# Modulation pieces placed in the mixers' state steps, expert rows loaded singly, and neighbourhood jobs started before the last values

### What is the reference?

```python
for l in range(2):
    h = h + 0.5 * swiglu_ffn(rmsnorm(h, ffn1_norm[l]), ...)
    p = rmsnorm(h, mix_norm[l]) @ w_mix_in[l]
    y = concatenate([short_conv_mixer(p_conv, ...), hgrn2_mixer(p_hg, ...), rwkv7_mixer(p_rw, ...)])
    h = h + y @ w_mix_out[l]
    h = h + memory_cross_attention(...)
    h = h + 0.5 * swiglu_ffn(rmsnorm(h, ffn2_norm[l]), ...)
```

```python
sa = einsum('bhij,bhj->bhi', state, a_t)
state = state * w_t + sa * b_t + v_t * k_t
y_t = einsum('bhij,bhj->bhi', state, r_t)
```

```python
mod = silu(c) @ w_mod[l] + b_mod[l]          # 1024 -> 6144, and the same for c_ctx
h = x * (1 + sc1) + sh1
y = mixer_ab(h, ...) if l == 0 else mixer_na(h, ...)   # grouped / neighbourhood attention
x = layer_norm(ALPHA * x + g1 * y)
ff = moe_ffn(x * (1 + sc2) + sh2, ...)       # 64 experts, the best 8 of each token, and a shared one
x = layer_norm(ALPHA * x + g2 * ff)
```

### Which lines change?

It has three parts. (1) After each step of the inverse 0.889 pieces become due instead of 1.334, so 16 pieces (10 to 25) stand in it; the next eight, 26 to 33, go into the state steps, two behind u0 and two behind u1 of each. ACT's share of them stands ahead of its casts of `mo`. The three `keep_busy` products of c1 are gone. (2) The neighbourhood's jobs start behind `na v0`, and `na v1` is made inside the pipeline at its third turn. (3) The gathers of tk 0 become one load of 512 KB for each of the eight rows, each with its own semaphore, and whoever uses a row waits for that row.

```diff
@@ weave
-                fill(1.334)
+                fill(0.889)
@@ pe_mixer, state_step
                     ins.then_inc(*pe.mark("ps", "u0", l, c, g))
+                do_fill(2)
...
                     ins.then_inc(*pe.mark("ps", "u1", l, c, g))
+                do_fill(2)
                 if c == 0:
...
                     ps = take(pe, "y", l, c, g)
-                    keep_busy(pe, ps, c)
@@ act_mixer
             def tail(level):
                 for _ in range(3):
                     level()
+                do_fill(4)
                 act_cast(act, mo, QUARTERS[0::3], "left", "attended", l, 1)
                 level()
+                do_fill(4)
                 act_cast(act, mo, QUARTERS[1:3], "left", "hgrn out", l, 1)
                 act_cast(act, mo + 1, QUARTERS, "left", "hgrn out", l, 1)
                 act_fill(act, l, fill.rest())
@@ Attention.run
                 for i in range(nj + 3):
+                    beside(i)
                     if i + 1 < nj:
                         scores(i + 1)
@@ neighbourhood, pe_mixer_na (the same on DVE and ACT)
-                             [("left", "na v1", 2), ("left", "na v1", 3)])
+                             [("left", "na v0", 2), ("left", "na v0", 3)])
...
-            for n in range(2):
-                pe_token_major(pe, f"na v{n}", key, ((2048 + 512 * n, 4),), uh)
-            pe_attention(pe, neighbourhood())
+            pe_token_major(pe, "na v0", key, ((2048, 4),), uh)
+
+            def second_values(i):
+                if i == 2:
+                    pe_token_major(pe, "na v1", key, ((2560, 4),), uh)
+
+            pe_attention(pe, neighbourhood(), second_values)
@@ sp_combine
+                if tk == 0:
+                    for k in range(4):
+                        sp.e.dma_start(GB(l, i).v(1024 * k, 1024), rows8[:, 4 * hf + k, :]).then_inc(
+                            *sp.first_rows[4 * hf + k].mark("first row", l, 4 * hf + k))
+                    return
@@ beside sp_combine
+        def row_loaded(eng, l, tk, k):
+            if tk == 0:
+                eng.wait_ge(*at("first row", l, k))
+            else:
+                eng.wait_ge(*at("pairs", l, 2 * tk + k // 4))
@@ dve_combine, summed
-                dve.wait_ge(*at("pairs", l, 2 * tk))
+                row_loaded(dve, l, tk, 0)
...
                 for k in range(1, 4):
+                    row_loaded(dve, l, tk, k)
```

More of the change, by code:

```diff
@@ L285, in build @@
         pairs_loaded = [semaphore(f"pairs_loaded{i}") for i in range(3)]
+        first_rows = [semaphore(f"first_rows{i}") for i in range(8)]
         SEC = {}
@@ L1690, in cols, with run @@
                 return small[:, o:o + 1], small[:, o + 1:o + 2], small[:, o + 2:o + 3]
-            def run(self, scores, normalise, exps, values, turn):
+            def run(self, scores, normalise, exps, values, turn, beside):
                 nj = len(self.jobs)
@@ L1708, in nothing, with pe_attention @@
             pass
-        def pe_attention(pe, A):
+        def pe_attention(pe, A, beside=nothing):
             def scores(i):
@@ L1736, in values, with dve_attention @@
                 ins.then_inc(*pe.mark("ps", A.name, "o", i))
-            A.run(scores, nothing, nothing, values, turn)
-        def dve_attention(dve, A):
+            A.run(scores, nothing, nothing, values, turn, beside)
+        def dve_attention(dve, A, beside=nothing):
             def normalise(i):
@@ L1773, in values, with act_attention @@
                     dve.next.tensor_copy(o, bank(A.name, "o", i)[:, col(m)]).then_inc(*dve.mark("left", A.name, "o", i))
-            A.run(nothing, normalise, exps, values, nothing)
+            A.run(nothing, normalise, exps, values, nothing, beside)
             dve.here("attended", A.name)
-        def act_attention(act, A):
+        def act_attention(act, A, beside=nothing):
             def exps(i):
@@ L1805, in normalise @@
                     act.next.activation(A.p(i), A.p(i), ACT.Copy, bias=0.0, scale=sm).then_inc(*act.mark("p", A.name, i))
-            A.run(nothing, normalise, exps, nothing, turn)
+            A.run(nothing, normalise, exps, nothing, turn, beside)
         XQ, XK, XO, XV = Reg(12288, 2048), Reg(14336, 2048), Reg(16384, 2048), Reg(18432, 2048)
@@ L2456, in dve_mixer_na, with values_out @@
                     dve.next.tensor_copy(NK.v(512 * m, 512), bank("na k", m)[:, :]).then_inc(*dve.mark("left", "na k", m))
-            for n in range(2):
+            def values_out(n):
                 dve_weights(dve, 4 * KT)
@@ L2461, in dve_mixer_na, with second_values @@
                     dve.next.tensor_copy(NV.v(1024 * i + 512 * n, 512), bank(f"na v{n}", i)[:, :]).then_inc(*dve.mark("left", f"na v{n}", i))
-            dve_attention(dve, neighbourhood())
+            def second_values(i):
+                if i == 2:
+                    values_out(1)
+            values_out(0)
+            dve_attention(dve, neighbourhood(), second_values)
             uh = na_halves()
@@ L2484, in act_mixer_na, with second_values @@
                     act.next.copy(NV.v(1024 * i + 512 * n, 512), bank(f"na v{n}", i)[:, :]).then_inc(*act.mark("left", f"na v{n}", i))
-            act_attention(act, neighbourhood())
+            def second_values(i):
+                if i == 2:
+                    values_out(1)
+            values_out(0)
+            act_attention(act, neighbourhood(), second_values)
             act.here("act", "na attended")
@@ L3163, in products @@
                         for k in ks:
-                            pe.wait_ge(*at("pairs", l, 2 * tk + 1))
+                            row_loaded(pe, l, tk, 4 + k)
                             pe.wait_ge(*at("diagonals", l, tk))
@@ L3427, in sp_program @@
             sp.pairs = [Arrival(s, at) for s in pairs_loaded]
+            sp.first_rows = [Arrival(s, at) for s in first_rows]
             sp.e.dma_start(PT_[:, :], params).then_inc(par_loaded, 16)
@@ L3453, in build @@
         sp_pairs.pairs = [Arrival(s, at) for s in pairs_loaded]
+        sp_pairs.first_rows = [Arrival(s, at) for s in first_rows]
         for l in range(2):
```

2 lines of the change are left out of this document (1 added, 1 removed).

### Where does the old version spend its time?

The page is one execution under the profiler, slowest core; times in us unless marked ns, Lnnn a source line. Parts: engine busy times, 40 slices in busy tenths (PEclk is TensorE's granted clock), DMA queues, the critical chain, the costliest instruction groups (busy, mean ns, idle before and its releaser), DMA issues.

```text
span 3591.9 us, 55026 instructions
## 1 busy us (share of the span) xinstructions
PE 3402.5 (95%) x21968; PEld 2856.1 (80%) x21968; DVE 2823.8 (79%) x3225; ACT 1553.2 (43%) x2135; POOL 665.3 (19%) x437
## 2 busy tenths in 40 slices
PE   8998899999997999999899999999899899999997
PEld 8996689999995789997556777777687777777776
DVE  8877777888877677976668888888674688888885
ACT  1013323000023223011334888888431458888883
POOL 0001100101002000101002444443100024444430
PEclk9999999999998899999999999999999999999999
DMA  6545333555545344541025999999752269999994
GB/s 238 185 169 212 142 130 141 188 188 185 187 155 206 118 153 153 188 165 71 10 108 204 380 378 371 370 370 378 277 199 106 83 248 349 349 354 346 343 350 156
DMA packets 119857, 799.47 MB, mean 223 GB/s; under 512 B 33824, under 2 KB 35872, under 8 KB 49440
## 3 DMA queue, kind: packets, MB, share of 16 engines
q1 hardware_dynamic: 78480, 735.14, 54.9%
q0 software_dynamic: 39024, 59.61, 4.6%
q10 hardware_dynamic: 2080, 1.05, 0.1%
HBM read 808.77 MB, written 71.83 MB: 245 GB/s over the span
## 4 chain that ended last, share of the span: by engine, by line
PE 80%; DVE 14%; ACT 3%; DMA 1%; issue 1%; DVEq 0%; POOL 0%; ACTq 0%; SPq 0%; POOLq 0%
PE ps L452 76%; PE ps L471 4%; DVE ring_r L399 2%; DMA arena<-yd_dram 1%; DVE ring_r L398 1%; DVE ring_r L417 1%; DVE ring L1385 1%; DVE arena L2332 1%; DVE arena L1258 0%; DVE ring L1305 0%; DVE arena L1236 0%; ACT arena L1498 0%; DVE arena L1243 0%; DVE mrow L2114 0%; ACT arena L1798 0%
## 5 line engine op out<-in xcount | busy, mean ns | idle before, releaser
L452 PE MATMUL ps<-arena_r,ring_r 128*128 128x256 f32 (+1 forms) x9776 | 1278.6, 289 | 37.3 <-DVE ring_r L399 15.7
L452 PEld LDWEIGHTS ps<-arena_r,ring_r 128*128 128x128 f32 x9776 | 1217.2, 190 | 73.9 <-DVE ring_r L399 15.9
L452 PE MATMUL ps<-ring_r,arena_r 128*128 128x512 f32 (+1 forms) x2906 | 804.5, 391 | 1.3 <-DVE arena_r L2201 0.9
L452 PEld LDWEIGHTS ps<-ring_r,arena_r 128*128 128x128 f32 x2906 | 527.1, 188 | 113.0 <-DVE arena_r L2201 1.3
L452 PE MATMUL ps<-arena_hi,arena_r 128*128 128x512 f32 x1540 | 507.7, 397 | 4.7 <-DVE ring_r L2918 4.7
L399 DVE TENSOR_TENSOR ring_r<-ring,ring_r 128x4096 fp32r<-128x4096 f32 (+2 forms) x104 | 445.4, 4283 | 3.6
L3034 POOL DMA_INDIRECT yd_dram<-arena,small x129 | 229.6, 1780 | 725.8 <-PE ps L471 643.2
L452 PEld LDWEIGHTS ps<-arena_hi,arena_r 128*128 128x128 f32 x1540 | 290.1, 188 | 69.4 <-DVE ring_r L2918 5.1
L2893 DVE TENSOR_TENSOR ring_r<-ring,ring_r 128x2048 fp32r<-128x2048 f32 x130 | 298.0, 2292 | 22.8 <-ACT ring_r L2957 15.7
L2893 DVE TENSOR_TENSOR ring_r<-ring,arena_hi 128x2048 fp32r<-128x2048 f32 x128 | 293.4, 2292 | 24.4 <-ACT arena_hi L2957 17.6
L3026 POOL DMA_INDIRECT arena<-xd_dram,small x129 | 272.8, 2115 | 152.2 <-DVE arena L2714 62.5
(11 more groups left out here) (350 smaller groups left out, 3545.5 us busy)
## 6 DMA issues: line engine op xcount, KB each, us to landing
ring<-wexp_dram SPq DMA_DIRECT2D x387, 1024.0 KB, 8.0
ring<-stream_dram SPq DMA_DIRECT2D x143, 2048.0 KB, 7.8
ring<-yd_dram SPq DMA_DIRECT2D x7, 2048.0 KB, 11.8
arena<-yd_dram SPq DMA_DIRECT2D x5, 2048.0 KB, 7.3
xd_dram<-arena POOLq DMA_DIRECT2D x6, 512.0 KB, 5.9
consts_sb<-consts_dram SPq DMA_DIRECT2D x1, 2242.0 KB, 16.0
arena<-xd_dram,small POOLq DMA_INDIRECT x129, 10.2
yd_dram<-arena,small POOLq DMA_INDIRECT x129, 9.0
```

What stands on the lines that cost most here:

```text
L452: return pe.e.matmul(ps, lhsT=lhsT, rhs=rhs, start=start, stop=stop, skip_group_check=True)
```

### What were the times without the change?

| what | value |
|---|---|
| median of 3 runs | 3590.26 us (3584.14 to 3594.81) |
| the profiled execution's own time | 3595.76 us |
| its span in the profile | 3591.9 us |
| PE busy | 3402.5 us (95%) |
| DVE busy | 2823.8 us (79%) |
| ACT busy | 1553.2 us (43%) |
| mean granted clock of PE | 0.972 of full |

### What happened to the run time?

Slower: a run takes 1.3% more time than it did.

The change made the kernel slower. Its median is 3641.69 us (four runs, 3640.48 to 3643.75) against 3592.53 us of the kernel before on the same chip (four runs, 3584.14 to 3602.45): a ratio of 1.013, 95% interval 1.0109 to 1.0152, or +49 us where +32 was forecast. The profiled execution has a span of 3642.0 us, 50.1 more than before.

The account below looks back on a forecast made before the run. PE, busy 95% of the span, was taken to bound the kernel. State steps +43, inverse -7, neighbourhood -2.2 and rows -1.5 gave +32 on 3590.3, so 3622 us; own range 3606 to 3631, eight in ten 3601 to 3645.

Parts of the forecast that it names:

- third rival: More is lost: rows one behind the other (+22), or the inverse loses clock; up to 3644, chance 0.10.
- The release of n = 9 starts the load of `mo`, and the state waits for it: State steps: the load is issued only behind piece 29, after u1; issue and landing take 7.9 us.
- first rival: Not slower: the load of `mo` is not bound to the release of n = 9; -9, 3582, chance 0.04.
- c0: First state step, end of u0 to the state: 16.8 us at full clock (+13.7 in layer 0), 20.4 at half.
- c1: Second state step, end of u0 to y: 8.5 us at full clock (+5.3 in layer 0), 11.4 at half.
- y: End of the state steps, y to its last copy: 6.2 us at full clock (-1.4 in layer 0), 7.7 at half.
- The clock: State steps of both layers: +27 at full clock throughout, +51 at mostly half; +43 taken.
- The inverse: Five half-products and three folds leave it per layer: about 3.5 us back per layer, -7 in all, bounds 0 and -15.5.
- second rival: The inverse was PE's and the clock holds: all 15.5 come back on +27; +7, 3598, chance 0.12.
- The neighbourhood: Scores ahead of `na v1`, first reciprocal right behind it: -2.2 us, bounds +3.5 and -5.7.
- The rows: Single-row loads of tk 0: -0.75 us per layer, -1.5 in all; third gather's wait unchanged, fourth gather starts earlier.
- far bound: Row loads of tk 0 do not overlap, eight in a row take 28 us: +11 per layer.

Follow-up runs that it names:

- e3: The change, but pieces 26 to 29 stay in the inverse and only 30 to 33 (n = 10) go into the state steps; 3588.58 us, ratio 0.9988.
- e5: The change, but ACT's copies of the sums of n = 9 and n = 10 stand behind the casts of `mo`; 3635.99 us, ratio 1.0108.
- e1: The kernel before with the first part of the change alone (pieces moved, no `keep_busy` products); 3644.0 us, ratio 1.0132.
- e10: The change with only pieces 30 to 33 in the state steps, ACT's copy behind the casts, idle products in the tail's gaps; 3593.04 us, ratio 0.9988.
- e2: The kernel before with the neighbourhood's order and the single rows alone, mixers as before; 3597.44 us, ratio 1.0003.
- e4: The change, but DVE's low parts of the first output chunk stand behind its copies of u1 and y; 3610.1 us, ratio 1.0039.
- e8: The kernel before without the three idle products ahead of y in c1; 3596.07 us, ratio 0.9996.
- e7: The kernel before with the neighbourhood's order, the single rows and idle products in the gaps of the mixers' tail; 3578.63 us, ratio 0.9954.
- e6: The change with idle products on PE in the waits of the mixers' tail; 3624.7 us, ratio 1.0092.

### Why was the prediction right, and where it was off?

The direction, the mechanism and the 8-in-10 range held. The forecast's own range (3606 to 3631) did not: the time lies 11 us above it and 20 above the forecast. It lies where the third rival has its number (up to 3644), but neither cause of that rival came: the rows did overlap, and the inverse lost no clock (granted 0.90 before and after in layer 0, 0.88 and 0.90 in layer 1). That the wide range held is thus partly luck: it was stretched for other reasons than the one that came. By its steps:

- **The release of n = 9 starts the load of `mo`, and the state waits for it.** Right: issue at 449.64 behind piece 29, cast at 457.49, state at 461.04. e3 takes the release back and the loss with it. The first rival (the load not bound to the release) falls.
- **c0.** Sized at 16.8 at full clock and 20.4 at half; measured 21.3 in both layers (439.71 to 461.04, 1259.04 to 1280.36).
- **c1.** 11.4 at half against 12.5 measured in layer 0 (474.03 to 486.57) and 11.7 in layer 1 (1293.35 to 1305.07). The fold was priced at 1.0 us, its time at full clock, and takes 1.87 at half; in layer 1's c1 it took 1.05. The chain behind it was right (ACT's copy, cast, low part); e5 shows that the load of `mo + 1` stood close behind.
- **y.** 7.7 at half against 7.84 (486.57 to 494.41), and the stretch from the state to u0 of c1 12.86 against 13.0.
- **The clock.** This is the term that was mis-sized. Both layers were given +27 to +51, and +43 was taken; it was +34.3 and +24.3, together +58.6. So 8 of the missing 16 are the choice of +43 below the bound of +51. The bound itself was 7 too low: layer 0 was assumed to fall to half only from the state on, but stood at half from the start of c0, which is +3.6 on c0 there, and the fold is 0.9 in each c0 and most of c1's excess. e1, at full clock in the same layer, shows that this was not bound to be so.
- **The inverse.** -3.5 per layer was said, -1.9 and -3.2 measured in this pair of profiles. Over the kernels with 24 pieces in it the inverse takes 125.1 to 130.9, over those with 16 123.0 to 128.8; the means over both layers of the five kernels of each kind (e3 and e10 have 20) are 126.8 and 124.8. So about 2 per layer, near DVE's account of its waits and far from the 7.75 of PE's work: the second rival falls.
- **The neighbourhood.** -2.2 was said. From ACT's last copy of `na v0` to the first product of `na out` it was 2741.58 to 2814.37 = 72.8 before and 2792.04 to 2862.86 = 70.8 after: -2.0. PE and DVE after, where the earlier trace rows had the wait and the reciprocal:

```profile
2792.77 2.81 PE L453 MATMUL ps<-arena 128*128 128x512 f32 x6 [0.77 <-ACT arena L2501]
...
2818.11 0.16 DVE L1752 RECIPROCAL small<-small 128x1 f32<-128x1 f32 x1
```

- **The rows.** -1.5 was said; it is about 0. Between the same marks as for e2 above it is 44.5 us instead of 44.8 in layer 0 and 51.5 instead of 51.0 in layer 1: +0.2. DVE's first row starts 3.8 us behind SP's first issue in layer 1 (3594.22 - 3590.44) instead of 7.4, as forecast. But the third gather is issued later and its wait, forecast as unchanged, grows from 2.25 to 5.73:

```profile
3590.44 1.75 SPq L3170 DMA_DIRECT2D arena<-yd_dram  x4
...
3594.32 0.47 SPq L3173 DMA_DIRECT2D ring<-yd_dram  x1
...
3594.22 0.75 DVE L3239 TENSOR_SCALAR arena<-arena,small 128x1024 f32<-128x1024 f32 x1 [14.35 <-DMA arena<-yd_dram]
...
3607.96 0.75 DVE L3239 TENSOR_SCALAR arena<-ring,small 128x1024 f32<-128x1024 f32 x1 [5.73 <-DMA ring<-yd_dram]
```

It is used 17.5 us after the first issue (3607.96 - 3590.44), where it was 17.1 (3557.92 - 3540.85). The gain of 0.75 per layer was to come from an earlier fourth gather. That is issued 9.0 us behind the first instead of 12.1, but DVE, which waits for it both times, uses it at 23.9 instead of 23.2 (3614.37 - 3590.44 and 3564.09 - 3540.85). The rows do overlap, so the far bound (+11 per layer) and that half of the third rival fall. The estimate from the Trainium skill, "DMA: Bandwidth & Descriptors", section "Anatomy of one DMA — SWDGE (gpsimd) path" (26 us for eight loads that do not overlap; the page gives its 2.0 us for loads issued by GpSimd, and these are issued by SP), is not borne out: with eight loads of 512 KB ahead of it in the place of two of 2 MB, the third gather came 0.4 us later.

The terms as measured: 58.6 - 5.1 - 2.0 + 0.2 = +51.7 against a span that grew by 50.1; the difference of 1.6 is not placed.

### What carries over to other kernels?

Before a piece of filling work is moved, ask what it releases: here a half-product of 1 us held a buffer whose next load took 8 us, and the work it was put beside stood behind that load. Where a queue has work that needs such a load, put it behind what others wait for (e4 returned 33 us by order alone, some 12 of them as clock that came back once the wait was gone). And price a chain of PE at both clocks, in each operation, since the same code ran at either (e1 and the change).

### What did the runs show of the hardware?

The granted clock of a stretch is not a property of its code alone. In three kernels whose mixers are the same up to y of c1, layer 0's steps took 40.4 and 42.0 us where the granted clock from 444 to 448 us was 1.00 (before, e2) and 47.3 where it was 0.50 (e8). In two with the change's mixer they took 63.1 with 1.00 from 440 to 448 us (e1) and 74.7 with 0.50 (the change). In all of them PE has gaps of up to 1.5 or 2.4 us in the pairs ahead. With idle products in those gaps the clock stayed at 1.00 from 424 to 468 us in layer 0 and dipped only once in layer 1 (0.79), and the kernel before became 0.46% faster (e7, with the rest of the change).

The load of one chunk (2 MB) that the chain waited for took 7.6 to 9.5 us from run to run (7.83 after, 9.41 in e1, 9.10 in e5's second). In e1 the load before it had been issued 4.2 us earlier (442.09 and 446.30), as in e6 (9.03 and 9.52), and in the kernel after 8.0, but e4's 8.96 had none issued within 15 us before it (450.62 and 466.18); what sets the longer time there is open.
